# Where the decay differences of a gated DeltaNet come from: gates and triangular matrices, or cumulative gates and one-hot picks

## The chip, the cores and the metric

One Trainium2 chip, all eight NeuronCores. Sixteen sequences are shared out two to a core, each core does the whole layer for its own two, and no core talks to another. The metric is the device time in microseconds (us) of the slowest core.

## The reference, cut to what matters

One layer of a hybrid decoder: RMSNorm, one input projection, two mixers side by side (native sparse attention with 8 heads; a gated DeltaNet, GDN, with 4 heads of width 128 in chunks of 64 tokens), output projection, SwiGLU, final norm. The change lies in the GDN mixer, where each token has one gate g per head:

```
gc = jnp.cumsum(g, axis=-1)                       # within a chunk of 64
decay = jnp.exp(jnp.where(incl, gc[..., :, None] - gc[..., None, :], -jnp.inf))
a = jnp.where(strict, jnp.einsum('nbhcd,nbhed->nbhce', kb, k) * decay, 0.0)
qk = jnp.where(incl, jnp.einsum('nbhcd,nbhed->nbhce', q, k) * decay, 0.0)
```

So for every tile of 128 tokens (two chunks) and every head, a 128x128 block of differences of cumulative gates is needed, whose exponential weighs two products.

## The kernel before, in words

A core does its two sequences one after the other (s = 0, 1), each in five stages with a barrier between them: **proj** (norm, input projection for the attention and the gates), **gproj** (projection, convolution and SiLU for the GDN), **mix** (attention and recurrence interleaved), **out** (output projection and second norm), **ffn**. Every engine has its own program, written out in order; semaphores wait on named events. `barrier` makes each engine wait for the last event of every other one.

The end of **proj** matters here. In `pe_proj` the 64 compression matmuls (s_KV, s_w) run, then the small ones (s_hid), then three float32 matmuls that give cumulative gates, chunk sums and chunk decays into PSUM bank 0 (event "cum"). In `dve_proj` VectorE makes g_all from the raw gates and, while the compression matmuls run, splits it into three bfloat16 parts gsp0 to gsp2 (hi, mid, lo, 64 columns each: 16 tiles by 4 heads; lines 741 to 749). Then it copies the small results, copies bank 0 to `cum` (line 759), subtracts, waits for ScalarE's exponential eg_all, and makes bg_all and nbeta. nbeta is VectorE's last event of the stage, so every engine's barrier waits for it.

In **mix**, `mixers` weaves four generators into one fixed order per engine: attention, and for a tile i of the GDN its head (tile i), back (tile i-1) and scan (tile i-2). A period has 11 slots (`NSLOT`) and there are 18 periods. `SHARE` says how many attention steps go into each half slot; it is worked out from `LOAD`, in which slot 0 of a period counts the step "D" with a weight of 2 on top. Three PSUM banks rotate among the GDN's products (`rec_take`), three serve attention scores, two attention outputs.

The step "D" opens a period. `pe_head` (its first lines, from 1210) writes the block of differences for the four heads, [128, 512] in float32, into one bank: per head and pair (m, n) it is cum[n] - cum[m], summed on the fly from the parts of g by triangular 0/1 matrices. Three matmuls of 512 columns (stationary nltri, moving a part of g held for 128 columns by a stride of zero) and twelve of 128 columns (stationary one column of a part, held 128 times by a stride of zero, moving ltri). `act_head` then takes Abs and Exp (Eb), `pool_head` makes EA and EQ out of Eb, and `dve_head` multiplies K^T K by EA (X) and K^T Q by EQ (qkT). In the profile the matmuls of this step are those that read s_gsp; s_cbf is the tensor of bfloat16 constants (ident, causal, ltri, nltri and others). Names stand as moving, then stationary operand.

In the scan, V0 of tile i-2 (products of s_gvb with s_gM and s_gSbf with s_gwTn) follows a few attention steps behind "D" on TensorE; ScalarE copies it (s_gvnew), after it has done Abs and Exp of "D".

At the start, SyncE issues the first tile of x and three constants (`sp_consts_first`: cbf, ropec, g1T; semaphore first_in), on which GpSimd waits before it starts the weight loads; then x tiles 1 and 2, and, ahead of tile 3, the other constants (`sp_consts`).

Of the kernel before, what the change touches and what calls it, by code (L numbers as in the profile page):

```python
# [9 lines left out]
BF16 = mybir.dt.bfloat16  # L10
I32 = mybir.dt.int32
AF = mybir.ActivationFunctionType
ALU = mybir.AluOpType
# [17 lines left out]
NFM = 16  # L31
NQK = 12
NTM = 288
NCBF = 8 * 128 + 32 + 2048


class Sig:
# [121 lines left out]
def build_program(tables, learning):  # L159
# [7 lines left out]
    def dram(name, shape, dt, kind="ExternalInput"):  # L167
        return nc.dram_tensor(name, list(shape), dt, kind=kind).ap()
# [14 lines left out]
    nsag_d = dram("nsag", [128, 4], F32)  # L183
    gdnc_d = dram("gdnc", [1, 8], F32)
    cf32_d = dram("cf32", [128, 386], F32)
    convw_d = dram("convw", [128, 48], F32)
    gng_d = dram("gng", [128, 1], F32)
    wout_d = dram("wout", [128, 8 * D], F32)
    g2_d = dram("g2", [128, 8], F32)
# [21 lines left out]

    sb = Arena(16512)
    cbf = sb("cbf", [128, NCBF], BF16)
    ident, ones_bf, causal, anti, strict, incl, ltri, nltri = (cbf[:, i * 128:(i + 1) * 128] for i in range(8))
    ovl = cbf[:, 1024:1056]
    cmpmask = cbf[:, 1056:1056 + 2048]
    cf32 = sb("cf32", [128, 3 * 128 + 2], F32)
    ltriT = cf32[:, 0:128]
    bones = cf32[:, 128:256]
# [13 lines left out]
    g_all = sb("g_all", [128, NT, 4], F32)  # L233
    dtb = sb("dtb", [128, 4], F32)
    negA = sb("negA", [128, 4], F32)
    gsp = [sb(f"gsp{i}", [128, 64], BF16) for i in range(3)]
    eg_all, egl_all, bg_all, nbeta = (sb(n_, [128, 64], F32) for n_ in ("eg_all", "egl_all", "bg_all", "nbeta"))
    decS = sb("decS", [128, 128], F32)
    rk, rk2, epsq = (sb(n_, [128, NT, 4], F32) for n_ in ("rk", "rk2", "epsq"))
# [8 lines left out]
    def b4(ap):  # L248
        return ap.unsqueeze(2).to_broadcast([128, 4, 128])
# [27 lines left out]
    cum = al("cum", [128, 256], F32)  # L277
    gind = al("gind", [128, 64, 2], F32)
    grem = al("grem", [128, 64], F32)
    wqk = al("wqk", [128, 2, 8, 512], BF16)  # L280
    wtm = al("wtm", [128, 8, NTM], BF16)
    w1 = al("w1", [128, 2, 16, 128], BF16)
# [116 lines left out]
    def mm(e, out, lhsT, rhs, start, stop, skip=False):  # L399
        return e.matmul(out, lhsT, rhs, start=start, stop=stop, skip_group_check=skip)  # L400
# [4 lines left out]
    def tt(e, out, in0, in1, op):  # L405
        return e.tensor_tensor(out=out, in0=in0, in1=in1, op=op)  # L406
# [22 lines left out]

    def sp_consts(e):  # L430
        for out, in_ in ((selc[:].rearrange("p a b -> p (a b)"), selc_d[:]), (nsag[:], nsag_d[:]), (cf32[:], cf32_d[:]),
                         (convw[:].rearrange("p a b -> p (a b)"), convw_d[:]), (gng[:], gng_d[:]), (g2T[:], g2_d[:]),
                         (fgb[:], fg_d[0:1, :].to_broadcast([128, D])), (dtb[:], gdnc_d[0:1, 4:8].to_broadcast([128, 4])),
                         (negA[:], gdnc_d[0:1, 0:4].to_broadcast([128, 4]))):
            e.dma_start(out=out, in_=in_).then_inc(*const_in.up("all", 16))
# [137 lines left out]
    def pe_proj(e, s):  # L573
        def transposes(i):
            p_dve.wait_ge(e, ("rope", s, i))
            p_act.wait_ge(e, ("tok", s, i))
            if i >= 2:
                p_act.wait_ge(e, ("even", s, i - 2))
                p_dve.wait_ge(e, ("odd", s, i - 2))
            for j in range(8):  # L580
                t = e.transpose(psb[6 + i % 2][:, j * 128:(j + 1) * 128], tok[i % 2][:, j * 128:(j + 1) * 128], ident)
            t.then_inc(*p_pe.up(("T", s, i)))

        pe_norm(e, s, 0)
        esel_in.wait_ge(e, s)
        for i in range(NT):
            tsl = slice(i * 128, (i + 1) * 128)
            if i + 1 < NT:
                pe_norm(e, s, i + 1)
            n_dve.wait_ge(e, ("hT", s, i))  # L590
            wqk_in.wait_ge(e, s)
            for side in range(2):
                if i >= 2:
                    p_dve.wait_ge(e, ("rope", s, i - 2))
                for kc in range(8):
                    m_ = mm(e, ps[2 * side + i % 2][:], hT[:, kc, tsl], wqk[:, side, kc, :], kc == 0, kc == 7)
                m_.then_inc(*p_pe.up((("Q", "K")[side], s, i)))
            wtm_in.wait_ge(e, s)
            if i:
                p_dve.wait_ge(e, ("graw", s, i - 1))  # L600
            for kc in range(8):
                m_ = mm(e, ps[4][:, 0:NTM], hT[:, kc, tsl], wtm[:, kc, :], kc == 0, kc == 7)
            m_.then_inc(*p_pe.up(("tm", s, i)))
            if i:
                transposes(i - 1)
        transposes(NT - 1)
        cw_in.wait_ge(e, s)
        if s == 0:
            p_dve.wait_ge(e, ("rope", s, NT - 1))
            for i2 in range(2):  # L610
                for l in range(16):
                    m_ = mm(e, ps[0][:, i2:i2 + 1], w1[:, i2, l, :], posT[:, i2, l:l + 1], l == 0, l == 15)
            m_.then_inc(*p_pe.up("cbias"))
        p_dve.wait_ge(e, ("odd", s, NT - 1))
        p_dve.wait_ge(e, ("rope", s, NT - 1))
        p_act.wait_ge(e, ("even", s, NT - 1))
        if s == 0:
            p_dve.wait_ge(e, "cbias")
        for q in range(4):
            g, i2 = q // 2, q % 2  # L620
            for l in range(16):
                m_ = mm(e, ps[q][:, 0:127], w1[:, i2, l, :], KV[:, 2 * i2 + g, l:l + 16 * 126 + 1:16], l == 0, l == 15)
            m_.then_inc(*p_pe.up(("hid", s, q)))
        for q in range(4):
            g, i2 = q // 2, q % 2
            p_act.wait_ge(e, ("hid", s, q))
            if q == 0:
                p_dve.wait_ge(e, ("graw", s, NT - 1))
            if i2 == 0:
                m_ = mm(e, ps[4 + q][:, 0:127], w2[:, 0:128], hid[q][:, 0:127], True, True)  # L630
            else:
                m_ = mm(e, ps[4 + q][:, 0:64], hid[q][:], w2[:, 128:192], True, True)
            m_.then_inc(*p_pe.up(("cmp", s, q)))
        p_dve.wait_ge(e, ("gind", s))
        const_in.wait_ge(e, "all")
        mm(e, ps[0][:, 0:64], ltriT, g_all[:].rearrange("p a b -> p (a b)"), True, True)
        mm(e, ps[0][:, 64:128], bones, g_all[:].rearrange("p a b -> p (a b)"), True, True)
        mm(e, ps[0][:, 128:256], ones_f, gind[:].rearrange("p a j -> p (a j)"), True, True).then_inc(*p_pe.up(("cum", s)))

    def act_proj(e, s):  # L640
        def transposed(i):
# [46 lines left out]
    def dve_proj(e, s):  # L688
# [49 lines left out]
        p_dve.wait_ge(e)  # L738
        gflat = g_all[:].rearrange("p a b -> p (a b)")
        tt(e, gind[:], gflat.unsqueeze(2).to_broadcast([128, 64, 2]), cind.unsqueeze(1).to_broadcast([128, 64, 2]), ALU.mult).then_inc(*p_dve.up(("gind", s)))  # L740
        e.tensor_copy(out=gsp[0][:], in_=gflat).then_inc(*p_dve.up("hi"))
        p_dve.wait_ge(e)
        tt(e, grem[:], gflat, gsp[0][:], ALU.subtract).then_inc(*p_dve.up("rem"))
        p_dve.wait_ge(e)
        e.tensor_copy(out=gsp[1][:], in_=grem[:]).then_inc(*p_dve.up("mid"))
        p_dve.wait_ge(e)
        tt(e, grem[:], grem[:], gsp[1][:], ALU.subtract).then_inc(*p_dve.up("rem"))
        p_dve.wait_ge(e)
        e.tensor_copy(out=gsp[2][:], in_=grem[:]).then_inc(*p_dve.up("lo"))
        p_pool.wait_ge(e, ("cmp0", s))  # L750
        for q in range(4):
            g, i2 = q // 2, q % 2
# [6 lines left out]
        e.tensor_copy(out=cum[:], in_=ps[0][:, 0:256]).then_inc(*p_dve.up(("cum", s)))  # L759
        p_dve.wait_ge(e)  # L760
        tt(e, cum[:, 64:128], cum[:, 64:128], cum[:, 0:64], ALU.subtract).then_inc(*p_dve.up(("last_c", s)))
        p_act.wait_ge(e, ("eg", s))
        tt(e, bg_all[:], eg_all[:], beta_all[:].rearrange("p a b -> p (a b)"), ALU.mult).then_inc(*p_dve.up("bg"))
        ts(e, nbeta[:], beta_all[:].rearrange("p a b -> p (a b)"), -1.0, None, ALU.mult).then_inc(*p_dve.up(("nbeta", s)))
# [385 lines left out]
    def h4(h):  # L1150
        return slice(h * 128, (h + 1) * 128)
# [4 lines left out]
    def of_tile(ap, i):  # L1156
        return ap[:, 4 * i:4 * i + 4]
# [41 lines left out]
    def pe_head(e, s, i):  # L1199
        tsl = slice(i * 128, (i + 1) * 128)  # L1200
        b = rec_take(e, s, "D", i)
        for j in range(3):
            mm(e, ps[b][:], nltri, b4(of_tile(gsp[j], i)), j == 0, False, True)
        for h in range(4):
            for j in range(3):
                m_ = mm(e, ps[b][:, h4(h)], gsp[j][:, 4 * i + h:4 * i + h + 1].to_broadcast([128, 128]), ltri, False, h == 3 and j == 2, True)
        m_.then_inc(*r_pe.up(("D", s, i)))
        yield
        yield
# [585 lines left out]
def _bf(a):  # L1795
    return np.asarray(a, dtype=np.float32).astype(ml_dtypes.bfloat16)
# [6 lines left out]
def _consts():  # L1803
# [13 lines left out]
    tt = np.arange(2048)[None, :]  # L1817
    c["esel"] = _bf(tt // 64 == np.arange(32)[:, None])
    cmpmask = np.where((16 * n + 31 <= tt) & (n < 127), 0.0, NEG).astype(np.float32)
    c["cbf"] = _bf(np.concatenate([ident, ones, causal, anti, strict, incl, incl, -incl, ovl, cmpmask], axis=1))  # L1820
    assert c["cbf"].shape[1] == NCBF
    ltriT = (same & (k <= t)).astype(np.float32)
    bones = same.astype(np.float32)
    cind = (np.arange(128)[:, None] // 64 == np.arange(2)[None, :]).astype(np.float32)
    c["cf32"] = np.ascontiguousarray(np.concatenate([ltriT, bones, ones, cind], axis=1))
    tq = np.arange(2048)[:, None]
    cur = tq // 64
# [64 lines left out]
```

## Time and profile before

| | us |
|---|---|
| three timed runs | 2678.36, 2678.40, 2774.76 |
| their median | 2678.4 |
| the profiled execution | 2677.95 |
| its span, first to last instruction, slowest core (core 1) | 2676.4 |
| span of the fastest core (core 2) | 2658.3 |

The profiled execution is 1.55 us longer than its span: what lies around the first and the last instruction. Busy times overlap between engines. The granted clock is TensorE's mean clock as a share of its full 2.4 GHz; its two levels are 1.2 and 2.4 GHz. "PEld" is the load of the stationary operand, which overlaps with matmuls.

| engine | busy us | share of the span |
|---|---|---|
| TensorE | 2279.4 | 85% |
| VectorE | 1427.0 | 53% |
| ScalarE | 1315.7 | 49% |
| GpSimd | 673.2 | 25% |

### The profile page before, as it was taken

The page shows a single profiled execution, that of the slowest core. Times are in us where ns is not written, and L with a number is a line of the kernel's source. Part 1 is how long each engine was busy: PE and PEld are TensorE (multiplying, and loading weights), DVE is VectorE, ACT ScalarE, POOL GpSimd, SP SyncE. Part 2 cuts the span into 40 slices and gives each one's busy share as a digit, 9 for nine tenths or more (in the row PEclk, how much of TensorE's full clock was granted, in tenths as well). Part 3 has the DMA queues.
Part 4 walks back from the last instruction along what each step waited for, and adds up shares of the span by engine and source line. Part 5 has one row for each costly group of instructions (what it writes and reads, how often), then busy time and mean ns, then how long its engine had stood idle before and what let it go on. Part 6 is the DMA issues. An engine that isn't in the chain of part 4 may idle for free.

```text
span 2676.4 us, 53127 instructions; the slowest of 8 cores (2658.3 to 2676.4 us)
## 1 busy us (share of the span) xinstructions
PE 2279.4 (85%) x17716; PEld 1295.3 (48%) x17716; DVE 1427.0 (53%) x2761; ACT 1315.7 (49%) x2751; POOL 673.2 (25%) x943
## 2 busy tenths in 40 slices
PE   3989678787879999999959896777778799999997
PEld 2644356565654444444425443565556544444443
DVE  5758677777656212211267686777676562122122
ACT  3868467777873111211147774677778631112111
POOL 3001135545540120010030111454555402200100
PEclk9989889998999999999979897899989899999999
DMA  7112000000008774352261110000000177734422
GB/s 167 64 17 32 1 6 6 6 6 6 10 6 263 123 116 97 103 79 48 102 163 48 21 29 1 6 6 6 6 6 10 40 256 118 118 87 103 79 55 87
DMA packets 65688, 167.52 MB, mean 63 GB/s; under 512 B 8976, under 2 KB 9104, under 8 KB 64656
## 3 DMA queue, kind: packets, MB, share of 16 engines
q0 software_dynamic: 40176, 77.85, 18.7%
q1 hardware_dynamic: 25248, 86.27, 9.4%
q8 instruction: 151, 2.47, 0.4%
q14 instruction: 113, 0.93, 0.1%
HBM read 208.37 MB, written 33.55 MB: 90 GB/s over the span
## 4 chain that ended last, share of the span: by engine, by line
PE 63%; DVE 15%; issue 9%; ACT 8%; DMA 2%; POOL 2%; DVEq 1%; ACTq 0%; SPq 0%; POOLq 0%
PE ps L400 61%; DVE s_gacc L414 4%; ACT s_PT L403 2%; DMA s_oxt<-x 1%; ACT s_gacc L403 1%; DVE s_sm L406 1%; DVE s_Sst L406 1%; ACT s_gxbuf L403 1%; DVE s_gM L406 1%; DVEq L59 1%; DMA s_gn_xt<-x 1%; DVE s_impsum L406 1%; ACT s_gq L403 1%; DVE s_selb L411 1%; ACT s_gX L403 1%
## 5 line engine op out<-in xcount | busy, mean ns | idle before, releaser
L403 ACT ACTIVATE s_PT<-ps 128x512 bf16<-128x512 f32 (+3 forms) x1152 | 520.7, 507 | 207.0 <-PE ps L400 197.9
L400 PE MATMUL ps<-s_hT,s_fwgu 128*128 128x512 bf16 x2816 | 612.4, 381 | 4.2 <-DVE s_hT L406 4.2
L400 PEld LDWEIGHTS ps<-s_hT,s_fwgu 128*128 128x128 bf16 x2816 | 276.4, 98 | 339.4 <-issue 10.0
L406 DVE TENSOR_TENSOR s_factT<-ps,s_fsgt 128x512 bf16<-128x512 f32 x176 | 121.7, 692 | 486.7 <-PE ps L400 479.3
L400 PE MATMUL ps<-s_QK 96*128 96x512 bf16 (+3 forms) x1088 | 367.7, 349 | 15.3 <-ACT s_PT L403 11.1
L403 ACT ACTIVATE s_fsgt<-ps 128x512 bf16<-128x512 f32 x176 | 105.1, 597 | 485.0 <-PE ps L400 485.0
L400 PE MATMUL ps<-s_Vtok,s_PT 128*128 128x65 bf16 x3296 | 285.7, 198 | 24.4 <-DVE s_onsa L406 18.3
L400 PE MATMUL ps<-s_fwd,s_factT 128*128 128x512 bf16 x1408 | 304.5, 379 | 0.0
L400 PEld LDWEIGHTS ps<-s_Vtok,s_PT 128*128 128x128 bf16 x3296 | 221.0, 101 | 125.4 <-issue 51.6
L414 DVE SCALAR_TENSOR_TENSOR s_gacc<-s_gxbuf,s_convw,s_gacc 128x512 f32<-128x512 f32 x288 | 213.9, 750 | 55.5 <-ACT s_gacc L403 27.8
L400 PE MATMUL ps<-s_hT,s_gwb 128*128 128x512 bf16 x1024 | 238.0, 383 | 6.0 <-DVE s_nbeta L410 6.0
L1510 POOL DMA_DIRECT2D s_fwgu<-wg x88 | 47.0, 534 | 757.9 <-PE ps L400 753.6
L400 PEld LDWEIGHTS ps<-s_fwd,s_factT 128*128 128x128 bf16 x1408 | 137.7, 98 | 166.2
L400 PE MATMUL ps<-s_cbf 128*128 128x128 bf16 (+1 forms) x768 | 188.8, 247 | 0.0
L406 POOL TENSOR_TENSOR s_onsa<-s_onsa,s_tmpo 128x256 f32<-128x256 f32 x128 | 92.7, 724 | 324.7 <-DVE s_tmpo L406 319.5
L403 ACT ACTIVATE s_fjunk<-s_fx3t 128x1024 bf16<-128x1024 f32 x32 | 33.8, 1056 | 254.7 <-DVE s_fx3t L406 254.7
L400 PEld LDWEIGHTS ps<-s_hT,s_gwb 128*128 128x128 bf16 x1024 | 94.8, 98 | 108.6 <-issue 11.2
L400 PEld LDWEIGHTS ps<-s_QK 96*128 96x128 bf16 x1088 | 111.0, 102 | 39.0 <-issue 24.7
L406 DVE TENSOR_TENSOR s_fx3t<-ps,s_fx2t 128x512 f32<-128x512 f32 x64 | 44.2, 691 | 157.5 <-PE ps L400 157.5
L406 DVE TENSOR_TENSOR s_gM<-ps,s_gM 128x512 bf16<-128x512 f32 x160 | 109.5, 684 | 29.1 <-PE ps L400 28.1
L400 PE MATMUL ps<-s_wqk,s_hT 128*128 128x512 bf16 x512 | 121.0, 391 | 0.0
L1192 DVE CAST s_gY<-ps 128x512 bf16<-128x512 f32 x128 | 88.0, 687 | 50.8 <-PE ps L400 49.3
(219 smaller groups left out, 3667.8 us busy)
## 6 DMA issues: line engine op xcount, KB each, us to landing
s_fwgu<-wg POOLq DMA_DIRECT2D x88, 256.0 KB, 4.1
s_fwgu<-wu POOLq DMA_DIRECT2D x88, 256.0 KB, 5.0
s_gn_xt<-x SPq DMA_DIRECT2D x32, 512.0 KB, 4.4
s_oxt<-x SPq DMA_DIRECT2D x32, 512.0 KB, 8.4
x2s<-s_ox2t SPq DMA_DIRECT2D x32, 512.0 KB, 6.3
s_fx2t<-x2s SPq DMA_DIRECT2D x32, 512.0 KB, 4.0
out<-s_fx3t SPq DMA_DIRECT2D x32, 512.0 KB, 2.9
s_fwd<-wd POOLq DMA_DIRECT2D x44, 256.0 KB, 6.3
```

The costliest lines, as they stand in the source:

```text
L59: e.wait_ge(self.sem, v)
L400: return e.matmul(out, lhsT, rhs, start=start, stop=stop, skip_group_check=skip)
L403: return e.activation(out=out, in_=in_, func=func, **kw)
L406: return e.tensor_tensor(out=out, in0=in0, in1=in1, op=op)
L411: return e.tensor_scalar(out=out, in0=in0, scalar1=s1, scalar2=s2, op0=op0, op1=op1)
L414: return e.scalar_tensor_tensor(out=out, in0=in0, scalar=scalar, in1=in1, op0=op0, op1=op1)
L1192: e.tensor_copy(out=Y[i % 2][1 - l % 2][:], in_=v4(rec_bank(f"Y{l}", i))).then_inc(*r_dve.up((f"Y{l}", s, i)))
L1510: e.dma_start(out=wgu[rg][:], in_=wg_d[u % NFC]).then_inc(*wgu_in[rg].up((s, u), 16))
```

## The change

The cumulative gates, which the kernel has in `cum` anyway, are split into three bfloat16 parts instead of g; the parts of a half of the tiles (3 parts by 32 columns = 96) are transposed once per sequence by TensorE, two transposes in all, into PSUM bank 1, and VectorE copies them to gcT (96 partitions: part by (tile, head) column; 2 halves; 128 tokens). In the step "D" a one-hot matrix `pick` (three stacked 32x32 identities, and the same negated) selects a head's row and adds the three parts within one contraction of 96. So "D" becomes one matmul of 512 columns and four of 128. The split moves from its place under the compression matmuls to behind `cum`, ahead of bg_all. ltri and nltri leave the constants; pick comes in by one more DMA.

```diff
-NCBF = 8 * 128 + 32 + 2048
+NCBF = 6 * 128 + 32 + 2048
...
-    gsp = [sb(f"gsp{i}", [128, 64], BF16) for i in range(3)]
+    gcT = sb("gcT", [128, 2, 128], BF16)
+    pick = sb("pick", [128, 2, 32], BF16)
...
+    gsp = al("gsp", [128, 2, 3, 32], BF16)
...
-                         (convw..., convw_d[:]), (gng[:], gng_d[:]), (g2T[:], g2_d[:]),
+                         (convw..., convw_d[:]), (pick[0:96].rearrange("p a b -> p (a b)"), pick_d[:]),
+                         (gng[:], gng_d[:]), (g2T[:], g2_d[:]),
...
     # pe_proj, behind the three float32 matmuls
+        p_dve.wait_ge(e, ("parts", s))
+        for a_ in range(2):
+            t = e.transpose(psb[1][0:96, a_ * 128:(a_ + 1) * 128], gsp[:, a_].rearrange("p j c -> p (j c)"), ident)
+        t.then_inc(*p_pe.up(("gcT", s)))
...
     # dve_proj
-        e.tensor_copy(out=gsp[0][:], in_=gflat).then_inc(*p_dve.up("hi"))
-        p_dve.wait_ge(e)
-        tt(e, grem[:], gflat, gsp[0][:], ALU.subtract).then_inc(*p_dve.up("rem"))
-        p_dve.wait_ge(e)
-        e.tensor_copy(out=gsp[1][:], in_=grem[:]).then_inc(*p_dve.up("mid"))
-        p_dve.wait_ge(e)
-        tt(e, grem[:], grem[:], gsp[1][:], ALU.subtract).then_inc(*p_dve.up("rem"))
-        p_dve.wait_ge(e)
-        e.tensor_copy(out=gsp[2][:], in_=grem[:]).then_inc(*p_dve.up("lo"))
...
     # behind cum and last_c
+        whole, rest = (ap.rearrange("p (a b) -> p a b", a=2) for ap in (cum[:, 0:64], grem[:]))
+        e.tensor_copy(out=gsp[:, :, 0, :], in_=whole).then_inc(*p_dve.up("hi"))
+        p_dve.wait_ge(e)
+        tt(e, rest, whole, gsp[:, :, 0, :], ALU.subtract).then_inc(*p_dve.up("rem"))
+        p_dve.wait_ge(e)
+        e.tensor_copy(out=gsp[:, :, 1, :], in_=rest).then_inc(*p_dve.up("mid"))
+        p_dve.wait_ge(e)
+        tt(e, rest, rest, gsp[:, :, 1, :], ALU.subtract).then_inc(*p_dve.up("rem"))
+        p_dve.wait_ge(e)
+        e.tensor_copy(out=gsp[:, :, 2, :], in_=rest).then_inc(*p_dve.up(("parts", s)))
+        p_pe.wait_ge(e, ("gcT", s))
+        e.tensor_copy(out=gcT[0:96], in_=psb[1][0:96, 0:256].rearrange("p (a t) -> p a t", a=2)).then_inc(*p_dve.up(("gcT", s)))
         p_act.wait_ge(e, ("eg", s))
...
     # pe_head, step D
-        for j in range(3):
-            mm(e, ps[b][:], nltri, b4(of_tile(gsp[j], i)), j == 0, False, True)
+        a_, c_ = i // 8, 4 * (i % 8)
+        mm(e, ps[b][:], gcT[0:96, a_, :], pick[0:96, 1, c_:c_ + 4].unsqueeze(2).to_broadcast([96, 4, 128]), True, False, True)
         for h in range(4):
-            for j in range(3):
-                m_ = mm(e, ps[b][:, h4(h)], gsp[j][:, 4 * i + h:4 * i + h + 1].to_broadcast([128, 128]), ltri, False, h == 3 and j == 2, True)
+            m_ = mm(e, ps[b][:, h4(h)], pick[0:96, 0, c_ + h:c_ + h + 1].to_broadcast([96, 128]), gcT[0:96, a_, :], False, h == 3, True)
```

## Rows read from the trace of the kernel before

**Rows 1.** Busy time by stretch: mix of sequence 0, proj of sequence 1.

```profile
core 1: us, PE busy (x) PEld busy (x) DVE busy (x) ACT busy (x) POOL busy (x), PEclk, DMA share, GB/s
...
297.90:812.00 514.10, 394.63 (x4964) 292.83 (x4965) 354.83 (x808) 355.82 (x788) 238.34 (x280) 0.90 0.05 9
...
1340.00:1482.50 142.50, 105.33 (x714) 62.95 (x715) 94.95 (x207) 82.23 (x175) 25.10 (x26) 0.80 0.39 99
```

**Rows 2.** Instructions on s_gsp: duration min/median/max in ns, first and last start.

```profile
L400 PE MATMUL ps<-s_cbf,s_gsp x384: 218/219/311, 299.2 to 2061.7; 128*128 128x128 bf16 x192
...
L400 PE MATMUL ps<-s_gsp,s_cbf x96: 376/378/631, 298.0 to 2060.9; 128*128 128x512 bf16 x96
```

**Rows 3.** TensorE in order of time: step "D" of tiles 0 and 1, and its followers.

```profile
297.96 1.44 PE L400 MATMUL ps<-s_gsp,s_cbf 128*128 128x512 bf16 x3 [3.22 <-DVE s_bg_all L406]
...
300.47 0.63 PE L400 MATMUL ps<-s_QK,s_kcT 96*128 96x512 bf16 x1
...
343.02 0.81 PE L400 MATMUL ps<-s_gsp,s_cbf 128*128 128x512 bf16 x3
343.67 0.83 PE L400 MATMUL ps<-s_cbf,s_gsp 128*128 128x128 bf16 x12
344.34 0.38 PE L400 MATMUL ps<-s_QK 96*128 96x512 bf16 x1
```

**Rows 4.** The chain that ended last, around "D" of tiles 4 and 12: start, us.

```profile
434.77 2.77 PE ps L400 x30
...
437.58 0.35 ACT s_PT L403
...
655.87 0.42 DVE s_onsa L406
```

**Rows 5.** Step s_gEb: what its engine sat idle for; ScalarE by time, tile 4.

```profile
  PE ps L400: 31.0, 30
...
436.34 0.60 ACT L403 ACTIVATE s_gEb<-ps 128x512 f32<-128x512 f32 x1 [0.74 <-PE ps L400]
...
437.57 0.58 ACT L403 ACTIVATE s_PT<-ps 128x512 bf16<-128x512 f32 x1
```

**Rows 6.** GpSimd and VectorE in order of time behind "D" of tile 3.

```profile
414.10 1.27 POOL L406 TENSOR_TENSOR s_gEA<-s_gEb,s_gEA 128x512 f32<-128x512 f32 x1
...
416.43 1.05 POOL L406 TENSOR_TENSOR s_Stmp<-s_Sst,s_decS 128x512 f32<-128x512 f32 x1
...
418.49 0.69 DVE L406 TENSOR_TENSOR s_Sst<-ps,s_Stmp 128x512 f32<-128x512 f32 x1 [0.53 <-PE ps L400]
```

**Rows 7.** All engines in order of time: the end of proj, sequence 0.

```profile
138.95 0.19 DVE L741 CAST s_gsp<-s_g_all 128x64 bf16<-128x64 f32 x1
...
140.20 0.20 DVE L749 CAST s_gsp<-s_grem 128x64 bf16<-128x64 f32 x1
...
152.58 0.23 DVE L406 TENSOR_TENSOR s_cum<-s_cum 128x64 f32<-128x64 f32 x1
...
154.20 0.23 DVE L406 TENSOR_TENSOR s_bg_all<-s_eg_all,s_beta_all 128x64 f32<-128x64 f32 x1 [1.40 <-ACT s_eg_all L403]
...
155.01 5.27 PE L400 MATMUL ps<-s_hT,s_gwb 128*128 128x512 bf16 x16 [3.07 <-DVE s_nbeta L410]
```

**Rows 8.** TensorE after a long wait (transposes of 96 columns); VectorE's copy from PSUM.

```profile
314.15 0.63 PE L1018 MATMUL ps<-s_cbf,s_selb 128*96 128x128 bf16 x4 [6.70 <-DVE s_selb L411]
...
L695 DVE COPY s_KV<-ps x32: 284/287/288, 57.1 to 1461.2; 64x256 bf16<-64x256 bf16 x32
```

**Rows 9.** The chain at the start of the kernel, and SyncE's last constant.

```profile
2.44 7.38 DMA s_g1T<-g
...
12.68 0.58 SPq L435 DMA_DIRECT2D s_negA<-gdnc  x1
33.05 27.01 SPq L460 DMA_DIRECT2D s_gn_xt<-x  x5
```

**Rows 10.** DMA issues at the start: KB each, median us to landing.

```profile
s_cbf<-cbf SPq DMA_DIRECT2D x1, 776.0 KB, 6.8
```

More of the change, by code:

```diff
@@ L185, in build_program @@
     cf32_d = dram("cf32", [128, 386], F32)
+    pick_d = dram("pick", [96, 64], BF16)
     convw_d = dram("convw", [128, 48], F32)
@@ L213, in build_program @@
     cbf = sb("cbf", [128, NCBF], BF16)
-    ident, ones_bf, causal, anti, strict, incl, ltri, nltri = (cbf[:, i * 128:(i + 1) * 128] for i in range(8))
-    ovl = cbf[:, 1024:1056]
-    cmpmask = cbf[:, 1056:1056 + 2048]
+    ident, ones_bf, causal, anti, strict, incl = (cbf[:, i * 128:(i + 1) * 128] for i in range(6))
+    ovl = cbf[:, 768:800]
+    cmpmask = cbf[:, 800:800 + 2048]
     cf32 = sb("cf32", [128, 3 * 128 + 2], F32)
@@ L431, in sp_consts @@
         for out, in_ in ((selc[:].rearrange("p a b -> p (a b)"), selc_d[:]), (nsag[:], nsag_d[:]), (cf32[:], cf32_d[:]),
-                         (convw[:].rearrange("p a b -> p (a b)"), convw_d[:]), (gng[:], gng_d[:]), (g2T[:], g2_d[:]),
+                         (convw[:].rearrange("p a b -> p (a b)"), convw_d[:]), (pick[0:96].rearrange("p a b -> p (a b)"), pick_d[:]),
+                         (gng[:], gng_d[:]), (g2T[:], g2_d[:]),
                          (fgb[:], fg_d[0:1, :].to_broadcast([128, D])), (dtb[:], gdnc_d[0:1, 4:8].to_broadcast([128, 4])),
@@ L1819, in _consts @@
     cmpmask = np.where((16 * n + 31 <= tt) & (n < 127), 0.0, NEG).astype(np.float32)
-    c["cbf"] = _bf(np.concatenate([ident, ones, causal, anti, strict, incl, incl, -incl, ovl, cmpmask], axis=1))
+    c["cbf"] = _bf(np.concatenate([ident, ones, causal, anti, strict, incl, ovl, cmpmask], axis=1))
     assert c["cbf"].shape[1] == NCBF
@@ L1824, in _consts @@
     cind = (np.arange(128)[:, None] // 64 == np.arange(2)[None, :]).astype(np.float32)
+    pick = np.concatenate([np.eye(32, dtype=np.float32)] * 3, axis=0)
+    c["pick"] = _bf(np.concatenate([pick, -pick], axis=1))
     c["cf32"] = np.ascontiguousarray(np.concatenate([ltriT, bones, ones, cind], axis=1))
```

## The prediction

> **What bounds the kernel now.** I read the spans of the cores first, then the busy times by stretch, then the chain of waits inside the stretch that the change touches, then the instructions around single steps. The change touches mix, the end of proj and the first microseconds; gproj, out and ffn keep their instructions. In mix of sequence 0 (514.1 us; sequence 1 takes 515.0) TensorE is busy 394.6 us, or 77%, VectorE and ScalarE 355 and 356 us, 69% each, GpSimd 238 us [rows 1]. No engine is full, so time there goes by a chain that hops between engines: TensorE works through its fixed order until it must wait for a result, and all results come from what it fed in before. Work taken off TensorE shortens the stage only where the chain lies on it at that moment.
>
> **Step "D", each time.** Per tile the matmuls of 512 columns fall from three to one and those of 128 from twelve to four: 3072 columns become 1024. Over the whole trace there are 96 and 384 of them [rows 2], that is 32 tiles. At full clock the step takes from 343.02 to 344.34, 1.32 us; cold, as the first thing of mix, from 297.96 to 300.47, 2.51 us [rows 3]. Both are proportional to the columns (3072 at 2.4 GHz would be 1.28, at 1.2 GHz 2.56), so after the change they are a third: 0.44 and 0.84 us. The new forms are those of before with 96 instead of 128 contraction rows, an operand held by a stride of zero included; the 512-column matmuls of s_gsp have a median of 378 ns, the others 219 [rows 2], and I keep these. Saved: 0.88 us in 30 tiles, 1.67 us in 2, on TensorE 29.7 us in all.
>
> **How much of it lies on the chain.** I followed the chain around each of the 32 steps. In 29 of them it lies on TensorE right through "D". Tile 4 is typical: one piece of 30 matmuls from 434.77 to 437.54 holds the step, and it ends in ScalarE's s_PT at 437.58 [rows 4]. In 3 it lies elsewhere and I count nothing: tile 12 of both sequences, where VectorE's s_onsa and what follows on the top-k path hold it at 655.87 [rows 4], and tile 5 of sequence 1. Uncapped this is 27 x 0.88 + 2 x 1.67 = 27.1 us.
>
> Next: what is late then? First ScalarE. It follows "D" with Abs, Exp, an s_PT and V0's copy without a break: tile 4 has Abs at 436.34 after 0.74 us of idle and s_PT at 437.57 [rows 5]. If "D" ends 0.88 us earlier, this run starts earlier by its idle time at most. All such waits for TensorE come to 31.0 us in 30 times [rows 5]; the two cold ones are 4.26 us each, so the other 28 have a mean of 0.80 us. Cut off at 0.88 each and summed over the 27 warm tiles on the chain, they let through 19.7 us; the two cold ones let all of 3.3 through. Cap: 23.0 us.
>
> Second, GpSimd and VectorE. Behind "D" of tile 3 GpSimd is busy without a break; its Stmp ends at 417.48 and VectorE uses it at 418.49 [rows 6]. That leaves 1.0 us where 0.88 is wanted: enough, just. EA starts at 414.10 only after an earlier GpSimd step, so this branch does not move at all, but its user waits for TensorE anyway. With several chains this near, some steps will hit the next one. The rows give 0 as lower end (every saving taken back by the next wait) and 27.1 as upper (29.7, were even the three steps off the chain to count). I take three quarters of the cap, since the two seconds that I could measure, 0.80 and 1.0 us against 0.88, stand near to it, but a third chain need only be late now and then: **17.3 us**.
>
> **The end of proj.** Taking the split away from under the compression matmuls gives nothing: its five operations (138.95 to 140.40 [rows 7]) are followed by some 9 us of idle VectorE. In its new place it is on the path, since bg_all and nbeta stand behind it on VectorE and every engine's barrier waits for nbeta, TensorE with the first gproj matmul (155.01), GpSimd with its first halo. Step by step: the subtraction at 152.58 takes 0.23, hi can start at 152.8, and the five take 1.45 us as before: 154.25. Before, bg_all started at 154.20, held up by ScalarE's table load and exponential [rows 7], so up to here the split costs almost nothing. Then the transposes: TensorE is cold; four like them take 0.63 us [rows 8], each further one 0.107 (128 columns at 1.2 GHz), so two take 0.42. The copy of 256 bfloat16 columns from PSUM is 0.29, by the copy of 64x256 [rows 8]. Two hand-overs between engines are estimated at 0.12 each, between the 0.04 from TensorE to ScalarE in [rows 4] and 0.2. bg_all starts at 155.20: 1.0 us later. Bounds: 0.76 without hand-overs, 1.5 if strided parts run slower than whole ones. Two sequences: **+2.0 us**. No order of another engine is passed: ScalarE's three exponentials need only cum, and its next work waits for gproj anyway. PSUM bank 1 was read by s_hid long before.
>
> **The start.** cbf shrinks by 256 of 3104 columns, 64 of 776 KB, of a DMA that takes 6.8 us [rows 10]; in proportion 0.56 us. But the chain goes over the small g1T, which lands at 9.82 [rows 9], behind the x tile as well. Bounds 0 and 0.6; I take **-0.3 us**, once. pick adds one issue on SyncE, about 0.6 us as its neighbour negA (12.68, 0.58), and the five constants behind it and x tile 3 come as much later. The queue is then free at about 13.9, and tile 3 goes out at 33.05, when its buffer is free [rows 9]: hidden by 19 us. Without that cover it would cost 0.6 us. The constants' users come behind 130 us.
>
> **Sum.** -17.3 + 2.0 - 0.3 = -15.6 us. The profiled execution has 2677.95 us (span 2676.4 and 1.55 around it), so 2662.35; the median of the runs is 0.45 higher: **2662.8 us**.
>
> **Rivals.**
>
> *The whole chain moves* (0.15): the cap does not bind, because work behind it shifts too. For it: in most tiles nothing but TensorE is on the chain for microseconds around "D". Against: the 0.80 us. -27.1 + 1.7 gives 2653.0 us.
>
> *The next wait takes most* (0.22): GpSimd's unbroken row with Stmp, the attention's VectorE work between output banks, or the top-k path hold the end, as they do in tile 12 already. A third of the cap, 7.7 us, remains: -7.7 + 1.7 gives 2672.4 us. With nothing at all left of it, 2680.1.
>
> *The clock* (0.05), the one that ends slower. Mix has a granted clock of 0.90 [rows 1], which is its two levels at 80% and 20% of the time. After 6.70 us of waiting the transposes at 314.15 run at the lower level (four in 0.63 us) [rows 8]. TensorE's busy share falls, by my sum, from 77% to 75%. If that tipped mix to the 0.80 of proj of sequence 1 [rows 1], another 206 of its 1029 us would be at 1.2 GHz; with 77% of them busy, half of 158 us is lost, 79 us, of which three quarters on the chain, 59: 2721.8 us. In proportion the gain is gone once mix's clock is below 0.87; from there on the kernel is slower. Against it: the wait of 6.70 us that cools the engine is VectorE's and grows no longer.
> The Trainium skill has the rule behind this, under "TensorE: Matmul & The Clock Gate", section "What's actually happening": the lower clock is the resting state and activity lifts it. It speaks against any change that only takes matmuls away from an engine that is not full; the row at 314.15 agrees with it. By the rule alone the step down would be possible and the time 2721.8; by the rows of this stage, where what is removed is 4% of TensorE's work, I hold it unlikely.
>
> *It does not do what it says* (0.02): one-hot operands read slower than the parts did. The forms of [rows 2] speak against it; at double the time per column "D" would take 0.88 us, the saving halves, and 2671 us result.
>
> **Numbers.** The forecast has 0.56, with its own range 2656 to 2669. To hold the time 8 times in 10 I go down to the whole chain and up past the next-wait case, 2649 to 2675. A measurement of this kernel tells about 2% from no change, 54 us. All but the clock case lie within it, and 29.7 us is the most that can be saved; faster by over 2% 0.01 (only if the clock rose), slower by over 2% 0.02, within 0.97.
>
> **What would show it.** "D" of 0.44 us warm and 0.84 cold, 160 matmuls in place of 480. ScalarE's wait ahead of Abs down from 31.0 us in 30 times to under 10. Mix at 505 to 507 us each, clock 0.89 to 0.90. bg_all about 1.0 us later behind cum, with two transposes and a copy ahead of it. The x tile 3 issue where it was or up to 0.6 us earlier. I am wrong if mix shortens by over 13 or under 4 us a sequence, if its clock leaves 0.88 to 0.92, or if the end of proj grows by over 1.5 us.

## The result and the profile after

The changed kernel takes 2666.14 us (median of six runs) against 2679.34 us for the kernel before, run in turn with it: a ratio of 0.9946, 95% interval 0.9932 to 0.9960. The runs that the comparison counts are 2662.88 to 2667.22 us. So it is faster by about 14.5 us and, at 2%, the same. The profiled execution has 2662.88 us and a span of 2661.3 us on its slowest core, 15.1 us less than before. Some runs of both kernels in which one die had a lower clock are left out of the ratio.

The cores of one execution differ by 17 us. Their first projection matmuls stand within 2 us of each other; they part in proj of sequence 0 (the copy of cum starts between 144.5 and 154.4 us) and in the two out stages (69 to 75 us each), and why was not tested. I therefore read the stages core by core, each from its first matmul to the first of the next stage, and give the median of the eight cores. "Lost" is TensorE's busy time times the share of the clock that was not granted in it: what the work would have been shorter by at full clock.

| us | before | after |
|---|---|---|
| mix, sequence 0 and 1 | 503.8, 505.2 | 494.5, 496.4 |
| TensorE busy in mix | 383.3, 383.7 | 372.0, 373.3 |
| lost of it to the lower clock | 31.9, 32.5 | 33.8, 35.7 |
| granted clock in mix | 0.908, 0.905 | 0.893, 0.892 |
| copy of cum to first gproj matmul | 3.0, 2.9 | 3.7, 3.7 |
| gproj | 142.9, 142.5 | 142.5, 141.8 |
| first ffn matmul to first gproj matmul of sequence 1 | 604.1 | 605.8 |

The step "D" in the kernel after: the matmuls on s_gcT and s_pick (duration min/median/max in ns), then TensorE in order of time around tile 1.

```profile
L403 PE MATMUL ps<-s_gcT,s_pick x128: 217/218/314, 300.8 to 2044.5; 96*128 96x128 bf16 x128
...
L403 PE MATMUL ps<-s_pick,s_gcT x32: 376/380/586, 300.5 to 2044.1; 96*128 96x512 bf16 x32
```

```profile
344.58 0.38 PE L403 MATMUL ps<-s_pick,s_gcT 96*128 96x512 bf16 x1
344.79 0.38 PE L403 MATMUL ps<-s_gcT,s_pick 96*128 96x128 bf16 x4
345.01 0.38 PE L403 MATMUL ps<-s_QK 96*128 96x512 bf16 x1
```

There are 160 matmuls in place of 480, of the same durations as in [rows 2], and the step lasts from 344.58 to 345.01, 0.43 us in place of 1.32 [rows 3]. Cold, as the first thing of mix, it lasts from 300.46 to 301.27, 0.81 us in place of 2.51.

What ScalarE sat idle for ahead of Abs, in the kernel after (the row of [rows 5] was 31.0 us in 30 times):

```profile
  PE ps L403: 5.7, 4
```

The end of proj in the kernel after, all engines in order of time, to set beside [rows 7]:

```profile
154.59 0.23 DVE L409 TENSOR_TENSOR s_cum<-s_cum 128x64 f32<-128x64 f32 x1
154.73 0.19 DVE L762 CAST s_gsp<-s_cum 128x64 bf16<-128x64 f32 x1
...
155.98 0.20 DVE L770 CAST s_gsp<-s_grem 128x64 bf16<-128x64 f32 x1
...
156.32 0.42 PE L645 MATMUL ps<-s_cbf,s_gsp 128*96 128x128 bf16 x2 [2.36 <-DVE s_gsp L770]
156.84 0.29 DVE L772 COPY s_gcT<-ps 96x256 bf16<-96x256 bf16 x1 [0.67 <-PE ps L645]
157.05 0.21 DVE L409 TENSOR_TENSOR s_bg_all<-s_eg_all,s_beta_all 128x64 f32<-128x64 f32 x1
...
157.72 1.01 PE L403 MATMUL ps<-s_hT,s_gwb 128*128 128x512 bf16 x2 [0.99 <-DVE s_nbeta L413]
```

bg_all starts 2.46 us after the subtraction on cum, where it was 1.62 (152.58 to 154.20). The two cold transposes take the 0.42 us and the copy the 0.29 us of the prediction; the strided split takes 1.45 us (154.73 to 156.18), as the whole one did.

Last, the stage that mattered, sequence 0, on the slowest core: core 1 of the kernel before, then core 5 of the kernel after. The columns are length, busy time of TensorE, weight loads, VectorE, ScalarE and GpSimd, then granted clock, DMA share and GB/s.

```profile
298.00:802.00 504.00, 384.59 (x4929) 288.78 (x4930) 352.42 (x804) 354.17 (x784) 234.94 (x274) 0.91 0.04 6
```

```profile
300.50:794.90 494.40, 372.54 (x4768) 279.39 (x4769) 354.03 (x804) 353.57 (x784) 234.89 (x274) 0.89 0.04 6
```

Both mix stages together are 18.1 us shorter by the medians. But TensorE's busy time fell by 21.6 us only, and not by the 29.7 us that the removed matmuls took. The clock tells where to look: 0.907 became 0.893 over both stages, and the time lost to the lower level rose from 64.4 to 69.5 us, though there was less work to lose it on.

### The profile page after: what moved, and what is told of

Read it like the earlier page. It is cut to its first block, busy times and chain, and to the rows that moved or that the text cites. A ratio compares the mean times of both kernels' runs of the same rounds, so it can differ in the third digit from the quotient of the medians.

```text
span 2661.3 us, 52502 instructions; the slowest of 8 cores (2644.1 to 2661.3 us)
## 1 busy us (share of the span) xinstructions
PE 2257.5 (85%) x17400; PEld 1278.1 (48%) x17400; DVE 1432.0 (54%) x2763; ACT 1314.6 (49%) x2751; POOL 672.8 (25%) x943
## 4 chain that ended last, share of the span: by engine, by line
PE 61%; DVE 16%; issue 9%; ACT 8%; DMA 3%; POOL 2%; DVEq 1%; ACTq 0%; SPq 0%; POOLq 0%
PE ps L403 59%; DVE s_gacc L417 4%; ACT s_PT L406 2%; DMA s_oxt<-x 1%; ACT s_gacc L406 1%; DVE s_sm L409 1%; DVE s_Sst L409 1%; DVE s_gM L409 1%; DMA s_gn_xt<-x 1%; ACT s_gxbuf L406 1%; DVEq L59 1%; ACT s_gq L406 1%; DVE s_impsum L409 1%; DVE s_selb L414 1%; ACT s_gX L406 1%
## 5 line engine op out<-in xcount | busy, mean ns | idle before, releaser
L406 ACT ACTIVATE s_fjunk<-s_fx3t 128x1024 bf16<-128x1024 f32 x32 | 33.8, 1057 | 254.6 <-DVE s_fx3t L409 254.6
```

The costliest lines, as they stand in the source:

```text
L406: return e.activation(out=out, in_=in_, func=func, **kw)
```

## The experiments

In the table, mix is the sum over both sequences of the medians of the cores, TensorE its busy time in them, and the clock the median granted clock of each sequence's mix. Rows without a ratio rest on one execution. d_one_matmul leaves out the positive gate of each difference, and the two no_abs kernels leave out Abs and the scale of the exponential, so these three do not compute the layer.

| kernel | mix, us | TensorE, us | clock | whole kernel |
|---|---|---|---|---|
| before | 1009.0 | 767.0 | 0.908, 0.905 | 1 |
| after | 990.9 | 745.4 | 0.893, 0.892 | 0.9946 |
| d_three | 1008.4 | 765.5 | 0.910, 0.902 | |
| d_two | 1000.0 | 755.9 | 0.896, 0.892 | |
| d_one_matmul | 987.2 | 734.8 | 0.895, 0.896 | |
| split_later | 988.1 | 741.8 | 0.894, 0.901 | 0.9932 (0.9917 to 0.9946) |
| no_abs_before | 999.0 | 768.1 | 0.900, 0.896 | |
| no_abs_after | 980.7 | 742.8 | 0.889, 0.894 | |
| keep_warm | 997.6 | 762.9 | 0.911, 0.910 | 0.9977 (0.9966 to 0.9988) |
| keep_warm_before | 1017.1 | 788.3 | 0.917, 0.914 | |
| filler4_after | 991.0 | 745.6 | 0.894, 0.889 | |
| filler8_later | 988.3 | 740.2 | 0.896, 0.895 | 0.9919 (0.9899 to 0.9939) |
| filler16_after | 989.6 | 739.8 | 0.896, 0.896 | |

**How mix follows the columns of D.** Two kernels issue the matmuls of D again, one leaves four out.

```diff
-        mm(e, ps[b][:], gcT[...], pick[...], True, False, True)
-        for h in range(4):
-            m_ = mm(e, ps[b][:, h4(h)], pick[...], gcT[...], False, h == 3, True)
+        for again in range(3):        # d_three; 2 in d_two
+            mm(e, ps[b][:], gcT[...], pick[...], True, False, True)
+            for h in range(4):
+                m_ = mm(e, ps[b][:, h4(h)], pick[...], gcT[...], False, h == 3, True)
```

> The changed kernel with the matmuls of the step D issued three times over (the last one counts), so 3072 columns as before the change, everything else as after it. If the shorter D is all that mix gained, the two mix stages take 1009 us together again (504.1 + 505.3 before, 495.0 + 496.5 after, medians of the eight cores), and the kernel is 0 to 2 us slower than before, for the end of proj. If part of the 18 us came from something else (the copies of gcT, other constants, the end of proj), mix stays under 1005 us.

Mix comes back to 1008.4 us, within 0.6 us of the kernel before: the gain of mix is the length of D. The copy of cum to the first gproj matmul stays at 3.6 to 4.1 us, as in the changed kernel. The whole kernel takes 2676.69 us, where the kernel before, run in turn with it, had 2675.36 to 2678.53, so the expected 0 to 2 us can't be told. ScalarE's wait ahead of Abs is the old one, 31.0 us in 30 times.

> The same issued twice: 2048 columns, half of the saving on TensorE (0.44 us a step). If mix follows TensorE's work in a straight line, the two mix stages take 1000.5 us together. If a cap of some 0.8 us of ScalarE's idle time lies behind the saving, the first half is had in full and the second in part, so mix lies below the straight line, at 997 to 999 us.

1000.0 us: the first half of the saving gives 8.4 us and the second 9.1. A cap of 0.8 us would have let the first half through in full and bent the line; it doesn't bend.

```diff
-        for h in range(4):
-            m_ = mm(e, ps[b][:, h4(h)], pick[...], gcT[...], False, h == 3, True)
+        # the 512-column matmul alone, with stop
```

> The changed kernel with D's four matmuls of 128 columns left out, so that only one cumulative gate, negated, stands in the block and not the difference: 512 columns, another 0.22 us a step less. Straight line: mix falls by a quarter of the gain again, 4.5 us, to 987 us together. Cap by ScalarE, whose wait ahead of Abs is already down to 5.7 us in 4 times: mix stays within 1.5 us of the 991.5 us after the change.

987.2 us, 3.6 less, and so near the straight line's 987. But sequence 0 falls by 0.5 us only and sequence 1 by 3.1, and there six cores have 492.9 to 493.5 us and two 496.0 and 496.7. A later pair, below, shows that mix of sequence 1 moves by 3.2 us with nothing changed in it, so this point can't tell a straight line from a clock step, and I don't use it.

**ScalarE behind D.** Both kernels with one instruction of ScalarE less.

```diff
-        act(e, Eb[:]..., ps[rec_bank("D", i)][:], AF.Abs).then_inc(*r_act.up(("abs", s, i)))
-        r_act.wait_ge(e)
-        act(e, Eb[:], Eb[:], AF.Exp, scale=-1.0).then_inc(*r_act.up(("E", s, i)))
+        act(e, Eb[:]..., ps[rec_bank("D", i)][:], AF.Exp, scale=-0.001).then_inc(*r_act.up(("abs", s, i)))
+        r_act.at["E", s, i] = r_act.n
```

> The kernel before with ScalarE's Abs left out (Exp with a scale of -0.001 straight from PSUM, so the block is near 1 and not the decay): 0.6 us of ScalarE less in each of 32 steps, 19.7 us in all. If ScalarE's row Abs, Exp, s_PT, s_gvnew holds the end behind D, the two mix stages fall from 1009.5 us by 10 to 17 us. If not, by under 5 us.

> The same in the changed kernel. My theory of the prediction, ScalarE as the next in line once D is short: the gain is clearly larger here than in the kernel before, at least 4 us more. Theory that took its place since the run with 2048 columns (no new neighbour, TensorE's clock gives part of it back): the gain is the same in both within 3 us.

Mix falls by 10.0 us in the kernel before and by 10.2 us in the changed one. So ScalarE's row behind D does hold the end for a part of its 19.7 us, but as much with a D of 1.32 us as with one of 0.43. It is no wall that the shorter D ran into. ScalarE as the cap is refuted by both tests.

**The split moved behind the barrier.** The five split operations and the copy of gcT go to the start of `dve_gproj`, the transposes behind the first eight matmuls of `pe_gproj`:

```diff
     # pe_gproj
             m_.then_inc(*g_pe.up(("p", s, cg, tb)))
+            if p == 0:
+                p_dve.wait_ge(e, ("parts", s))
+                for a_ in range(2):
+                    t = e.transpose(psb[7][0:96, a_ * 128:(a_ + 1) * 128], gsp[:, a_]..., ident)
+                t.then_inc(*p_pe.up(("gcT", s)))
```

> The changed kernel with the split, the two transposes and the copy of gcT moved from ahead of the barrier to the start of gproj, where VectorE waits 4 to 5 us for the first projection (transposes behind the first eight matmuls, PSUM bank 7). My theory: the stretch from the copy of cum to the first gproj matmul goes from 3.7 us back to 2.95 us in each sequence, mix and the length of gproj stay, so the kernel is 1.5 us faster than the changed one, about 2664.5 us. Rival: the first convolution or the cold start of TensorE takes it back and gproj grows by as much; the time stays at 2666 us.

2658.34 us, ratio to the kernel before 0.9932. Its counted runs, 2656.78 to 2659.64 us, all lie below those of the changed kernel. The first part is as expected: from the copy of cum to gproj it is 3.0 and 2.9 us again. The transposes cost TensorE little and the copy lies in VectorE's wait for the first projection. TensorE and VectorE in order of time, kernel split_later:

```profile
157.74 0.28 PE L811 MATMUL ps<-s_cbf,s_gsp 128*96 128x128 bf16 x2
...
158.12 0.29 DVE L876 COPY s_gcT<-ps 96x256 bf16<-96x256 bf16 x1 [2.70 <-PE ps L811]
```

The second part was not expected: mix of sequence 1 takes 493.1 us in place of 496.4, with every instruction in it the same; mix of sequence 0 has 495.0 in place of 494.5. VectorE's 804 operations show where the 3.2 us arise. On core 3 the changed kernel is 0.4 us ahead of split_later at 100 us into the stage, 1.2 us behind at 117, 1.0 behind at 191, 2.35 behind at 208 and 3.3 behind at the end. So there are two steps, of 1.6 and of 1.35 us. Two stretches of 10 us, 110 and 190 us into the stage, on core 3: the changed kernel, then split_later.

```profile
1724.80:1734.80 10.00, 7.35 (x86) 5.58 (x83) 5.99 (x13) 6.51 (x15) 6.75 (x8) 0.83 0.01 3
1804.80:1814.80 10.00, 8.80 (x80) 6.29 (x80) 9.10 (x18) 6.75 (x14) 5.46 (x6) 0.66 0.00 0
```

```profile
1723.80:1733.80 10.00, 7.38 (x105) 5.48 (x103) 7.57 (x15) 6.74 (x16) 8.24 (x9) 1.00 0.01 2
1803.80:1813.80 10.00, 8.54 (x109) 6.10 (x110) 9.04 (x25) 7.95 (x17) 4.44 (x6) 1.00 0.00 0
```

In the second stretch the changed kernel ran 80 matmuls in 8.80 us busy at a clock of 0.66, split_later 109 in 8.54 us at 1.00. All eight cores of the changed kernel have both dips, and no core of split_later has either. In the changed kernel the second fall comes 1.1 us behind a wait of 1.06 us, with one of 0.67 us ahead of that; split_later has the same two waits and keeps its clock.

**Does what goes before mix set the clock in it?** Filler matmuls of 512 columns at the very end of TensorE's gproj, into a bank that is not in use:

```diff
         vtok_transposes(46)
         vtok_transposes(47)
+        for _ in range(4):        # 16 in filler16_after, 8 in filler8_later
+            mm(e, ps[5][:], ident, cmpmask[:, 0:512], True, True)
```

> The changed kernel with four such filler matmuls. Nothing in mix itself is touched. Clock theory: mix of sequence 1 holds a stretch (190 to 200 us in) at a granted clock of 0.66 that the kernel with the later split, with the same instructions there, has at 1.00, and which of the two it is hangs on what TensorE did before; so the filler may move mix of either sequence by up to 3 us, with the clock of the stretch, and by more than the 0.4 us of a warm first D. If the later split's 3.25 us in mix of sequence 1 had another cause than the clock, mix stays at 495.0 and 496.4 us within 1 us.

> The changed kernel with sixteen: more than the wait holds, so gproj grows by 0.5 to 3 us. Clock theory: as for four, mix moves by up to 3 us together with the granted clock of its stretches, in whichever direction. Rival: mix at 495.0 and 496.4 us within 1 us.

> The kernel with the later split, and eight filler matmuls of 512 columns into the idle PSUM bank 5 at the very end of TensorE's gproj, where it waits 3.0 us at the barrier. The first D and the scores behind it then start at 2.4 GHz: 0.4 us saved on D and up to 1 us behind it, in each sequence; the two mix stages fall from 988.2 us by 1 to 3 us and gproj keeps its length. Rival: what starts warm turns cold at another place later, or the filler outlasts the wait: mix and gproj together within 1 us, or longer.

Four change nothing: 494.5 and 496.5 us. Sixteen give 493.9 and 495.8 us (gproj grows by 1.8 and 1.7). The cores of that execution fall into two groups: four take 494.5 to 494.9 us in mix of sequence 1, four 496.7 to 498.0. Core 3, with 494.9 us, 110 us and then 180 us into the stage:

```profile
1728.80:1738.80 10.00, 7.25 (x108) 5.73 (x109) 7.40 (x15) 6.84 (x16) 7.71 (x9) 1.00 0.01 2
1798.80:1818.80 20.00, 16.33 (x205) 11.95 (x203) 15.23 (x35) 16.31 (x37) 10.71 (x12) 0.91 0.01 2
```

The four faster cores have no dip 110 to 120 us in, as core 3 here, and the four slower ones have it. At 190 us in, all eight have one, of 3.4 or 6.8 us. Without either dip the stage takes 492.3 to 493.6 us on all sixteen cores of split_later and filler8_later; with both, 496.1 to 497.0 on all sixteen of the changed kernel and filler4_after. So mix of sequence 1 goes with the granted clock in these two places, with some 3.3 us between the ends. What tips the clock there I can't say, since four filler matmuls left both dips as they were, and sixteen took one away on half of the cores. The eight of filler8_later leave mix at 988.3 us: the rival is right there. On core 3 of sequence 1 VectorE's first operation of mix comes 1.3 us earlier than in split_later, and 63 us in, 0.2 us of that is left. Its 2657.24 us is no measurable step beyond split_later.

**Can filler in the long waits keep the clock up?** In the selection and the last output step of `pe_attn`, the bank is taken first, then filler, then the wait for VectorE:

```diff
                 _, k, ob, before = step
-                a_dve.wait_ge(e, ("selb", s, k))
                 if before:
                     a_dve.wait_ge(e, before_event(s, before))
+                for _ in range({0: 16, 1: 8, 2: 8}.get(k, 0)):
+                    mm(e, ps[OUTB[ob]][:], ident, cmpmask[:, 0:512], True, True)
+                a_dve.wait_ge(e, ("selb", s, k))
```

> The kernel with the later split, and filler matmuls of 512 columns where TensorE waits for VectorE anyway: 16, 8 and 8 ahead of the selection transposes of the groups k = 0, 1, 2, and 20 ahead of the last output transposes, each into the bank that is overwritten right after. Clock theory: the granted clock of mix rises from 0.90 to 0.92 or more, what follows those waits runs at 2.4 GHz, and the two mix stages together fall from 988.2 us by 3 to 8 us; out gets a warm start too. Rival: the filler delays what it should warm, or the cold stretches lie off the chain: mix within 1.5 us, or longer.

> The same filler in the kernel before. If the clock costs the changed kernel what the long D did for it before, the gain here is smaller than in the kernel with the later split; if the filler's worth has nothing to do with D, it is the same within 1.5 us of mix.

A miss in both: mix is 9.4 us longer than in split_later, and 8.1 us longer than in the kernel before, though the clock over both sequences is 0.911 and 0.916. The two losses agree within the 1.5 us that was set for a filler whose worth has nothing to do with D. The idle time at k = 1 and 2 did not end with selb, but with the bank, which VectorE frees by s_tmpo. TensorE in order of time, the kernel after:

```profile
315.49 0.63 PE L1029 MATMUL ps<-s_cbf,s_selb 128*96 128x128 bf16 x4 [6.54 <-DVE s_selb L414]
...
334.70 0.63 PE L1029 MATMUL ps<-s_cbf,s_selb 128*96 128x128 bf16 x4 [2.98 <-DVE s_tmpo L409]
```

So the filler of k = 1 and 2 starts when the wait is over and delays what follows: 3.2 to 3.6 us each time on core 1, 13.9 us over both sequences. At k = 1 the transposes behind it are no faster either (0.63 us at 327.86). At k = 0, where it lies in the wait, it does warm the transposes. TensorE in keep_warm, core 1:

```profile
301.40 5.24 PE L403 MATMUL ps<-s_cbf 128*128 128x512 bf16 x16 [1.26 <-DVE s_onsa L409]
306.68 0.40 PE L1032 MATMUL ps<-s_cbf,s_selb 128*96 128x128 bf16 x4
```

0.40 us in place of 0.63. That a better placed filler would pay is left open.

## Why the prediction came out, point by point

**The time.** Forecast 2662.8 us, measured 2666.1; the forecast change was -15.6 us, the measured about -14.5 (ratio) and -15.1 (spans).

**Step D.** Right in each number: 0.43 us for 0.44, cold 0.81 for 0.84, same durations per form within 2 ns.

**What mix gains.** Forecast 17.3 us, measured 18.1. The size was right and its reason was not. I had put a cap of 23.0 us, from ScalarE's idle time ahead of Abs, and three quarters of it. That idle time did fall as said, from 31.0 us to 5.7, but ScalarE caps nothing: half the saving gave half the gain (d_two), and without Abs both kernels gain the same (10.0 and 10.2 us). My reading is that the nearness of another engine in a single step isn't a limit when its own work starts earlier by the same chain. That two factors, the cap and the three quarters, gave the right product is luck. The length of the stage was misread too: the 514.1 us run to 812.00, but out begins at 802, so 504.0 us of it are mix, and "505 to 507 us each" should have been ten less (measured 494.5 and 496.4). The sum does not use it.

**What took the rest.** The chain showed 27.1 us on TensorE. Two things took a part of it, and the traces show both. The first is that the chain leaves the step. It passes D outside TensorE in 3 of the 32 steps of the kernel before and of d_three, in 6 of d_two and in 11 of the changed kernel (12 on two of its cores), the same on every core of the others. The chain at tile 5 of sequence 0: before (core 1, D at 465.2), where it is TensorE's, and after (core 5, D at 464.77), where it is GpSimd's. At tiles 2 and 3 it is VectorE's (s_gM among others).

```profile
465.24 1.79 PE ps L400 x19
```

```profile
464.72 1.04 POOL s_gs L409
```

If the eight steps that left the chain gave nothing, 19 warm and 2 cold ones would leave 20.1 us, by an estimate from the 0.88 and 1.67 us a step; if they gave all, 27.1. So the prediction's "a third chain need only be late now and then" was the sound part of its three quarters. The second is the clock. Of the 29.7 us of removed work 8.1 did not show in TensorE's busy time. The time lost to the lower level rose by 5.1 us, and it should have fallen by 1.7, for the two cold steps that ran at half speed; that makes 6.8 of the 8.1. How much of each reached the end of the stage can't be parted with these runs.

**The clock rival** had been given 0.05, as a step to 0.80 and 59 us. Its mechanism was there, at a seventh of the drop: 0.014. I had priced 0.01 of clock at 7.9 us of TensorE's work; measured are 5.1 us lost for 0.014, since the additional time at the lower level lies more in waits than in work (some 10 of 25 us in work, by the granted clock of the busy stretches). So a small part of the gain went this way, and none of it turned the sign. "TensorE: Matmul & The Clock Gate" of the Trainium skill, section "What's actually happening", says that activity lifts the clock from its resting level; the fall from 0.907 to 0.893 as work was taken away agrees with it. But the clock does not simply follow the work: d_one_matmul, with less still, has 0.895 and 0.896, and split_later, with the same work as the changed kernel, 0.901 in sequence 1.

**The next wait takes most**, and **the whole chain moves**: mix lies between the two, at 18.1 against 7.7 and 27.1. The first had the right engines: GpSimd's row and VectorE hold the end in eight more steps.

**The end of proj.** Forecast +1.0 us a sequence, measured 0.7 and 0.8. The two hand-overs were 0.14 and 0.10 us, for 0.12 each. What was mis-sized is where one VectorE operation follows another: hi starts 0.14 us after the subtraction starts (154.73 after 154.59) where I let the whole 0.23 pass, and bg_all starts at 157.05 while the copy runs to 157.13. What I had not seen is that gproj is then 0.4 and 0.7 us shorter. It is so in d_three too (142.6 and 141.7), where D is as long as before, so it doesn't come from D. In split_later it is 0.5 and 0.4 us shorter as well, though the split has left the end of proj. The cause was not tested.

**The start.** Forecast -0.3. The first projection matmul stands at 38.0 to 40.0 us before and at 37.8 to 39.7 after: nothing that can be told from the scatter of the cores. pick's DMA was hidden, as said.

**Not forecast:** the stretch from ffn to gproj is 1.7 us longer, of which 0.8 is the end of proj and 0.6 the first ffn, by the medians of its length (457.2 to 457.8 us). I didn't look for its cause.

## What to carry to other kernels

Where a row of small products is summed against 0/1 matrices tile after tile, forming the sum once and picking from it is worth its columns, here two thirds of the step. Count the columns, look in the chain whether the step lies on it, and take a part off for the steps that will leave the chain and for the clock. Test a supposed next bottleneck by half the change: a cap that all steps share bends the line. A straight line does not say that no other engine has taken over anywhere, though: here the chain left D in 3, 6 and 11 of 32 steps, and the two halves still gave 8.4 and 9.1 us. And put one-off work behind the barrier into the wait of the engine that does it: the split and the copy of gcT cost 0.8 us a sequence ahead of the barrier and nothing that shows behind it, and split_later, at 0.9932 of the kernel before, is the version to keep. Some 1.5 us of what it gains over the changed kernel are the moved split; the 3.2 us in mix of sequence 1 go with the clock and may be lost again with another change ahead of them; that was not tested beyond the fillers.

## What the runs showed of the hardware that I had not expected

The granted clock can dip in a stretch whose only waits are short: 8.80 us of 10 busy, at 0.66, where a kernel with the same instructions there, and the same waits of 0.67 and 1.06 us just ahead, has 1.00. With two such dips a stage of 495 us took some 3.3 us more, and most of that arose at the two places, alike on the eight cores of an execution (496.1 to 496.9 us with both, 492.6 to 493.5 with neither), so it is no scatter of single cores. In filler16_after one of them came on four cores of eight, and these took some 2 to 3 us longer than the others. A comparison of two kernels to less than 4 us can hang on it.

Nor does a full TensorE always have the higher level. The compression matmuls of proj (127 columns, read from s_KV with a step of 16 elements) run back to back from 134.55 us in the kernel before, at a granted clock of 0.50 all the way. Core 1, a stretch of them:

```profile
139.60:149.20 9.60, 9.60 (x43) 5.32 (x42) 0.59 (x3) 1.27 (x4) 0.00 (x0) 0.50 0.00 1
```
